# Hybrid encoder trunk: the merged tile of the last stage held in two PSUM banks in place of SBUF

**Profiler page.** How to read it: one execution, slowest core, us unless ns; L and a number is a source line. 1 busy time by engine, 2 the same in 40 slices (tenths; PEclk the granted TensorE clock), 3 DMA queues, 4 the chain that set the end, 5 groups by cost and what they waited for, 6 DMA issues and landing times. The chain is left out here.

```text
span 833.5 us, 13165 instructions; the slowest of 8 cores (824.8 to 833.5 us)
## 1 busy us (share of the span) xinstructions
PE 782.1 (94%) x4906; PEld 737.1 (88%) x4906; DVE 476.8 (57%) x896; ACT 406.1 (49%) x795; POOL 301.6 (36%) x170
## 2 busy tenths in 40 slices
PE   5999999999999999996889999888999999999987
PEld 3788879999999999996779889888999998999987
DVE  3566531218778779992577777304544664656741
ACT  4534331035454456553556666525565666864431
POOL 4100032033353454644553443231003333457762
PEclk9999999999999999999989999998999999999999
DMA  7354334132543646468985853079967323225652
GB/s 197 125 156 133 132 86 133 73 96 74 160 132 111 168 135 177 139 182 226 302 207 121 204 127 105 26 189 279 232 161 200 107 77 102 76 80 159 193 167 72
DMA packets 64945, 121.28 MB, mean 146 GB/s; under 512 B 7281, under 2 KB 40305, under 8 KB 63474
## 3 DMA queue, kind: packets, MB, share of 16 engines
q1 hardware_dynamic: 61570, 108.38, 46.8%
q10 hardware_dynamic: 3312, 12.06, 5.0%
HBM read 95.57 MB, written 24.84 MB: 144 GB/s over the span
## 5 line engine op out<-in xcount | busy, mean ns | idle before, releaser
L1049 POOL TENSOR_TENSOR keep_turns<-keep_x,keep_turns 128x1024 fp32r<-128x1024 f32 (+1 forms) x43 | 87.8, 2044 | 162.3 <-ACT keep_turns L1042 162.3
L691 DVE RECIPROCAL qk_qk<-qk_qk 128x416 f32<-128x416 f32 (+4 forms) x47 | 111.0, 2362 | 21.3 <-ACT qk_qk L648 21.3
L526 POOL TENSOR_TENSOR early_lo<-keep_x,early_hi 128x1024 fp32r<-128x1024 f32 x25 | 60.1, 2406 | 70.5 <-ACT early_hi L522 70.5
L612 POOL TENSOR_TENSOR qk_qk_lo<-qk_qk,qk_qk_hi 128x416 fp32r<-128x416 f32 (+4 forms) x47 | 45.4, 965 | 79.7 <-ACT qk_qk_hi L656 79.7
L719 PE MATMUL qk_acc<-keep_turns,early_hi 128*128 128x416 f32 (+2 forms) x208 | 67.4, 324 | 0.9 <-PEq L142 0.9
L720 PE MATMUL qk_acc<-early_kv_lo,early_hi 128*128 128x416 f32 (+2 forms) x208 | 67.3, 324 | 0.0
L721 PE MATMUL qk_acc<-keep_turns,early_lo 128*128 128x416 f32 (+2 forms) x208 | 67.3, 324 | 0.0
L719 PE MATMUL qk_acc<-keep_q_hi,early_hi 128*128 128x352 f32 (+1 forms) x200 | 65.6, 328 | 0.8 <-POOL early_lo L526 0.8
L833 POOL TENSOR_TENSOR aa_prob<-aa_prob,aa_stat 128x2048 f32<-128x2048 f32 (+1 forms) x12 | 43.2, 3600 | 62.4 <-DVE aa_stat L886 62.4
L720 PE MATMUL qk_acc<-keep_q_lo,early_hi 128*128 128x352 f32 (+1 forms) x200 | 65.4, 327 | 0.0
L721 PE MATMUL qk_acc<-keep_q_hi,early_lo 128*128 128x352 f32 (+1 forms) x200 | 65.4, 327 | 0.0
(11 more groups left out here) (205 smaller groups left out, 2164.2 us busy)
## 6 DMA issues: line engine op xcount, KB each, us to landing
keep_x<-in_w_qk SPq DMA_DIRECT2D x25, 512.0 KB, 5.3
keep_turns<-k_a SPq DMA_DIRECT2D x16, 512.0 KB, 7.7
keep_turns<-q SPq DMA_DIRECT2D x92, 88.0 KB, 6.2
keep_x<-in_w_mrg ACTq DMA_DIRECT2D x15, 512.0 KB, 4.2
keep_x<-in_x SPq DMA_DIRECT2D x12, 512.0 KB, 3.9
keep_x<-in_w_mrg SPq DMA_DIRECT2D x12, 512.0 KB, 4.0
keep_near<-in_bias_b SPq DMA_DIRECT2D x15, 320.0 KB, 8.1
v_a<-val_v_out SPq DMA_DIRECT2D x16, 256.0 KB, 2.7
```

The costliest lines, as they stand in the source:

```text
L526: pool_e.tensor_tensor(w_lo[n % n_w], w_raw[n % 2], w_hi[n % n_w].bitcast(F32), ALU.subtract).then_inc(w_low, 1)
L612: pool_e.tensor_tensor(qk_lo[m % 2][:, 0:w], qk[m % 2][:, 0:w], qk_hi[m % 2][:, 0:w].bitcast(F32), ALU.subtract).then_inc(lo_ready, 1)
L691: dve.reciprocal(r[:, 0:w], r[:, 0:w]).then_inc(inv_ready, 1)
L1049: pool_e.tensor_tensor(w_lo[j % n][:, 0:ks, :], raw[j % n][:, 0:ks, :], w_hi[j % n][:, 0:ks, :].bitcast(F32), ALU.subtract).then_inc(w_low, 1)
```

**Old kernel.**

- three runs: 838.11, 837.84, 834.48 us (median 837.84)
- the profiled execution: 835.31 us
- its span, slowest core (core 1): 833.5 us
- spans of the eight cores: 824.8 to 833.5 us
- mean granted clock of the cores: 0.982 to 0.992

**Reference program.**

```
oa = rms_norm(oa, subln_g) * (1 - lam_init)           # branch A only, per head
ya = (oa * silu(za)) @ w_proj_a                       # [tokens, 512] @ [512, 1024]
yb = (ob * silu(zb)) @ w_proj_b
yc = (oc * silu(zc)) @ w_proj_c
m  = sigmoid(ga) * ya + sigmoid(gb) * yb + sigmoid(gc) * yc
x  = x + m @ w_out                                    # [tokens, 1024] @ [1024, 1024]
```

**Change tried.** The two tiles m[0] and m[1] are now the two PSUM banks `sums[0]` and `sums[1]`. The tiles `square` stay where they were in SBUF, under their own name, and `part` stays in SBUF too. The output inputs `xy` have eight buffers of their own in both kernels.

```
-        m, part = [space[:, s * TM:(s + 1) * TM] for s in range(2)], space[:, 2 * TM:3 * TM]
+        square, part = [space[:, s * TM:(s + 1) * TM] for s in range(2)], space[:, 2 * TM:3 * TM]
...
-        square, root = m, [part, xy[1][:]]
+        root = [part, xy[1][:]]
         acc = [pool.ps(f"acc{s}", [P, TM]) for s in range(n_acc)]
         sums = [pool.ps(f"sums{s}", [P, TM]) for s in range(2)]
+        m = [bank[:] for bank in sums]
```

**Effect.** The edit hardly moved the run time (-0.48%).

The changed kernel takes 834.88 us, the median of 20 runs, against 839.04 us for 20 of the kernel before; the ratio is 0.9952 with a 95% interval of 0.9934 to 0.997, so 4.0 us less, between 2.5 and 5.5. The profiled execution took 832.79 us. (Each set of 20 holds two slow runs, 3 to 8% longer than its median, which the ratio leaves out.)

A forecast was written before the change was run, and what follows sets the result against it. PE, busy 94% of the slowest core's span, was taken as the bound, so only its 2.57 us wait for DVE counted. With cores 1 and 5 ending at 830.9 us, 836.6 - 2.5 gave 834.1 us, range 831.6 to 837.2.

The forecast's parts named there:

- Which wait: First output job, core 1: PE's one wait for DVE's low part of m, 2.57 us, would go whole.
- The lock: On DVE: an instruction with two SBUF inputs waits for the POOL instruction under way; low parts reach 2551 ns.
- Price of PSUM: Merge tiles on DVE: sums, low parts and first products take 0.53 us each with PSUM, like today's products.
- What is late next: ACT's last high parts of m: 0.2 us to spare on core 1; 1.04 us of wait remain on core 4.
- The size: Span's end: core 1 saves 2.57 us, core 5 1.85 us, both end at 830.9 us; 2.5 us taken off.
- Rival A: Slowest core falls to the lower clock behind its wait; removing the wait gains 4.0 us: 832.6 us; chance 0.18.
- The base: Whole kernel before the change: median of all four executions, 836.6 us, from which the saving was taken.
- Rivals C: DVE's long merge instructions are its own semaphore waits, not POOL's doing; nothing changes, 836.6 us; chance 0.08.
- D: Writing and rereading PSUM on DVE is dear; it bounds the kernel past 1.18 us each: 844 or 874 us; chance 0.05.

The follow-up runs named there:

- the long delay: The changed kernel with two 352-column reciprocals on unread tiles between the last sum and the last two low parts; ratio to the kernel before 1.0003.

**Why the prediction was right, and where it was short.**

- *Which wait.* PE's only large wait in the last part of the stage, for `mrg_m_lo`, was the place, as predicted: putting it back put the whole time back. One row was misread on the way: the 300 matmuls of the earlier trace rows are not the branch projections, which have 24 x 12 = 288 and on core 1 run from 748.17 to 794.96 us. The 0.161 us for each, the only thing taken from that row, stands.
- *What makes it.* The lock, read from three ends that line up with POOL's and from products that are never long, is shown by the two runs that took the causes apart: with `part` in PSUM only the instructions with two SBUF inputs stayed long, and with short POOL instructions those beside them were long no more.
- *Price of PSUM.* Taken at 0.53 us for each of the three kinds on DVE; measured 532 to 533 ns (writing PSUM), 524 (low part). The two that write PSUM take 7 ns more than the 525 of the earlier trace rows. The low part, whose first input moved there, takes 524 ns, and 525 with both inputs in SBUF where POOL's instructions are short; the 511 ns of the earlier trace rows are those of a low part right behind another, which takes 515 now. The high part on ACT takes 447 ns, where 451 were predicted. By the Trainium skill's table ("VectorE: DVE Perf Modes", the section on the TRN2 errata) each PSUM source would cost an estimated 65 ns more. The sums show 7 ns and the low part 4 at most, so the measurement decides against that here.
- *What is late next.* ACT behind weights that a DMA brings, predicted with 0.2 us to spare on core 1 and a remainder of 1.04 on core 4. Measured: nothing left on core 1, 0.33 to 0.56 on three others. The cores change places from run to run, so this holds for the mechanism, not for core 4.
- *The size: this step was short.* The sum gave 2.5 us, the stage shows 3.6 and the times 4.0 (2.5 to 5.5). So 2.5 is the lower end of what the times allow. The term that was mis-sized is the clock. The prediction took core 1, last in one execution, as the one whose loss counts, and as its clock had not fallen behind its wait of 2.57 us it left the clock's part to a rival (A, 0.18). But which core is last is chance, so what counts is the mean over the cores. The mean wait went from 2.5 to 0.2 us, 2.3 of the 3.6; the other 1.3 us, by subtraction, lie behind it, in the first output job (0.6) and the seven others (0.7). About 1.0 of them is the clock's: in the kernel before, the first output job less the wait and the other seven take together 33.3 us on the four cores whose clock fell and 31.3 on the four where it stayed at 1.00, and half of the cores lose this difference of 2.0. The remaining 0.3 came with the wait itself, in part because the first matmul behind it takes 0.43 us and not 0.16. No run changed the clock alone. Rival A described the mechanism, and its gain of 4.0 is what the times show, but at a chance of 0.18; its clock term should have been in the sum.
- *The base.* 836.6 us came from four executions; twenty have a median of 839.0. With the true saving the two errors, 2.4 too low and 1.5 too small, left the 834.1 us 0.8 us from the measured 834.9. That the two cancel is luck.
- *Rivals C and D* are out: the sums changed, and the four changed DVE instructions of a tile take 0.53 us each, far from 1.18.

**What to carry to other kernels.**

Where a DVE instruction's duration jumps between runs of the same shape, lay it beside POOL's rows: if it ends when a POOL instruction ends and has two SBUF inputs, one input in a PSUM bank that has become free ends that, at a cost here of 7 ns where the result goes to PSUM too. It pays only where an engine that bounds the kernel waits for it: the same hold cost nothing beside the first seven tiles and 3.6 us at the last. Average such a gain over all cores and count in what the clock does behind a wait, not on the one core that was last in one profile.

**What the runs showed of the hardware that I had not expected.**

Behind PE's wait for `mrg_m_lo` the granted clock fell in 19 of the 25 cases in which the wait was over 2 us (13 cores in two profiles of the kernel before, eight with the long delay, three with `part` in PSUM, one with short POOL instructions), in 3 of 6 between 1.8 and 2.0 us, and in none of 21 cores where it was shorter. It is not the length alone: 3.15 us left it at 1.00 on one core, 1.86 us made it fall on another. Where it fell, the lowest window of 5 us shows 0.50 to 0.82.

The clock of 0.81 is something else: there PE was busy without a break before it and, but for 0.04 us, during it, and it lasted 5 to 16 us at a time. The cores had it in pairs (0 and 1, 2 and 3, and so on), the same in windows of 4 us. It appeared in the branch projections of two kernels on one chip, not in four on another, one of them the same kernel, and on a third chip on cores 4 and 5 of the changed kernel. It is also the level at which cores 0 to 3 of that third chip stood for 70 to 93 us on end in this stage, and cores 0, 1, 4 and 5 of the kernel before on the second, ahead of it. What brings it on is open; none of my runs changes it alone.
